# Norm sums of a decoder trunk: squares of four channel blocks added on GpSimd in fp32 before TensorE, and constants waited for at their first use

### What is the reference?

```python
def rms_norm(x, g):
    xf = x.astype(jnp.float32)
    y = xf * lax.rsqrt(jnp.mean(xf * xf, axis=-1, keepdims=True) + EPS)
    return (y * g.astype(jnp.float32)).astype(x.dtype)

def reference(x, p, ...):
    for i in range(DEPTH):                                  # DEPTH = 4, x is (8, 2048, 1024)
        h = rms_norm(x, norm_mix[i])
        x = x + mixer_block(h, w_in[i], ..., w_branch[i], w_out[i])   # four gated branches
        h = rms_norm(x, norm_mlp[i])
        x = x + jnp.square(jax.nn.relu(h @ w_up[i])) @ w_down[i]
        h = rms_norm(x, norm_ple[i])
        x = x + (p[i] @ w_ple[i]) * jax.nn.sigmoid(h @ w_ple_gate[i])
    return rms_norm(x, norm_final)
```

### What was edited?

The squares are kept in fp32, in 6 slots in place of 8 bf16 blocks. GpSimd adds them in pairs and the pairs in fours (three adds for a half of the channels), the last add writing bf16 into one of 4 slots; TensorE multiplies two such blocks by ones in place of eight. GpSimd's adds stand between its load issues in one program. The sums move from behind the second to behind the third output block, and the norm's application from blocks 3 to 7 to blocks 4 to 7. From the second layer on, the first projections run over two token tiles with the first pair of slabs before the next pair is used. SyncE holds the second token tile of x until the first weight slab has landed; GpSimd issues the first slabs once half of the first tile of x has landed; each constant is waited for at its first use. The last six of the 16 expansions of convolution weights on VectorE move in between the products of the next stage.

```diff
-N_SUMS = 1
-N_APPLY = {3: (0, 1), 4: (2, 3), 5: (4, 5), 6: (6,), 7: (7,)}
-P_SUMS = 1
-P_APPLY = {3: (0,), 4: (1, 2), 5: (3, 4), 6: (5, 6), 7: (7,)}
-A_ORDER = [(tt, c) for tt in range(TT) for c in range(4)]
+NSQ = 6
+NQS = 4
+N_SUMS = 2
+N_APPLY = {4: (0, 1), 5: (2, 3), 6: (4, 5), 7: (6, 7)}
+P_SUMS = 2
+P_APPLY = {4: (0, 1), 5: (2, 3), 6: (4, 5), 7: (6, 7)}
+A_FIRST = [(tt, c) for tt in range(TT) for c in range(4)]
+A_LATER = [(tt, c) for cp in (0, 2) for tt in (0, 1) for c in (cp, cp + 1)] + [(tt, c) for tt in (2, 3) for c in range(4)]
...
-    pv = Tb[:, 0:2 * S].rearrange("p (a b) -> p a b", b=S)
-    TB = Tb[:, 4096:4096 + NJ * TW].rearrange("p (j b) -> p j b", b=TW)
+    pv = G[:].rearrange("p c t -> p (c t)")[:, 2 * D:2 * D + 2 * S].rearrange("p (a b) -> p a b", b=S)
+    SQ = Traw[:, 0:NSQ * TW].rearrange("p (s b) -> p s b", b=TW)
+    QS = Tb[:, 2 * NSQ * TW:(2 * NSQ + NQS) * TW].rearrange("p (s b) -> p s b", b=TW)
...  # SyncE
+        q.wait_ge(*slab_landed("in", 0, 512))
         for tt in range(1, TT):
             e.dma_start(out=xT[:, tt, :, :], in_=xv[:, :, ts(tt)]).then_inc(*sig("x_in%d" % tt, 0, by=16))
...  # GpSimd
+        def quad(l, st, tt, h):
+            sq = [SQ[:, known.slot[("sq", l, st, tt, 4 * h + k)] if known else 0, :] for k in range(4)]
+            for k in (0, 2):
+                q.wait_ge(*at("sq", l, st, tt, 4 * h + k + 1))
+                e.tensor_tensor(out=sq[k], in0=sq[k], in1=sq[k + 1], op=ALU.add).then_inc(*sig("p_pair", l, st, tt, h, k // 2))
+            n = len(quads)
+            if n >= NQS:
+                q.wait_ge(*at("mm_ms", *quads[n - NQS]))
+            ...
+            q.wait_ge(*at("p_pair", l, st, tt, h, 1))
+            e.tensor_tensor(out=QS[:, n % NQS, :], in0=sq[0], in1=sq[2], op=ALU.add).then_inc(*sig("p_quad", l, st, tt, h))
...
+        for j in range(0, NJ // 2, 2):
+            q.wait_ge(*at("x_first%d" % j))
         load_in(0, 512)
         load_in(0, 0)
-        for j in range(0, NJ, 2):
+        quad(0, "mix", 0, 0)
+        for j in range(NJ // 2, NJ, 2):
             q.wait_ge(*at("x_first%d" % j))
         load_in(0, 512 + 256)
+        quad(0, "mix", 0, 1)
...  # the other quads stand between the load issues of their stages, for instance:
+            load_pg(0)
+            load_pg(1)
+            quads_of(l, "ple", range(TT - 1))
+            load_pg(2)
+            load_pg(3)
+            quad(l, "ple", TT - 1, 0)
...  # TensorE
         def norm_sums(l, st, tt):
             p = take("mm_ms", l, st, tt)
-            for j in range(NJ):
-                q.wait_ge(*at("sq", l, st, tt, j))
-                i = e.matmul(p[:], lhsT=ones[:], rhs=TB[:, j, :], start=(j == 0), stop=(j == NJ - 1))
+            for h in range(2):
+                q.wait_ge(*at("p_quad", l, st, tt, h))
+                i = e.matmul(p[:], lhsT=ones[:], rhs=QS[:, known.slot[("qs", l, st, tt, h)] if known else 0, :],
+                             start=(h == 0), stop=(h == 1))
...
         q.wait_ge(*at("const"))
-        q.wait_ge(*at("kconst"))
...  # ScalarE
-            if sq_sums[0] is not None:
-                q.wait_ge(*at("mm_ms", *sq_sums[0]))
+            n = len(sq_read)
+            if n >= NSQ:
+                q.wait_ge(*at(*sq_read[n - NSQ]))
...
-            e.activation(out=TB[:, j, :], in_=xT[:, tt, j, :], func=AF.Square).then_inc(*sig("sq", l, st, tt, j))
+            e.activation(out=SQ[:, n % NSQ, :], in_=xT[:, tt, j, :], func=AF.Square).then_inc(*sig("sq", l, st, tt, j))
...
-        q.wait_ge(*at("vecs0", 0))
+        e.activation(out=RS[:, 0, 0:1], in_=epsc[:, 0:1], func=AF.Square)
...  # VectorE
-        q.wait_ge(*at("rat"))
-        q.wait_ge(*at("eye"))
-        q.wait_ge(*at("kconst"))
...
-            for qd in range(len(A_ORDER) - A_CONV, NQ):
-                conv_weights(l, qd)
...
+            qd = 4 * TT - A_CONV
             for half in range(2):
                 for tt, c in tiles_of(half):
...
+                    if qd < NQ:
+                        conv_weights(l, qd)
+                        qd += 1
```

More of the change, by code:

```diff
@@ L106, with a_order @@
 FIRST = 2
+def a_order(l):
+    return A_FIRST if l == 0 else A_LATER
 def emit_program(known):
@@ L316, in load, with quads_of @@
             e.dma_start(out=dst, in_=src).then_inc(*sig("ring%d" % s, *key, by=16))
+        quads = []
+        def quad(l, st, tt, h):
[6 more added lines that the diff above has]
+                q.wait_ge(*at("mm_ms", *quads[n - NQS]))
+            quads.append((l, st, tt))
+            cnt.slot[("qs", l, st, tt, h)] = n % NQS
+            q.wait_ge(*at("p_pair", l, st, tt, h, 1))
+            e.tensor_tensor(out=QS[:, n % NQS, :], in0=sq[0], in1=sq[2], op=ALU.add).then_inc(*sig("p_quad", l, st, tt, h))
+        def quads_of(l, st, tiles):
+            for tt in tiles:
+                for h in range(2):
+                    quad(l, st, tt, h)
         def load_in(l, c0):
@@ L342, in pool_program @@
         e.dma_start(out=kc_sb[:], in_=cst_d[:, 0:384].rearrange("p (a b) -> p a b", b=128)).then_inc(*sig("kconst", by=16))
+        q.wait_ge(*at("x_in2", 0))
         load_params(0)
         for l in range(DEPTH):
[L345 to L352, removed]
+            load_in(l, 2048)
+            load_in(l, 2560)
+            if l == 0:
+                quads_of(l, "mix", range(1, TT))
+            else:
+                quad(l, "mix", TT - 1, 1)
+            load_in(l, 2048 + 256)
+            load_in(l, 2560 + 256)
             load_in(l, 1536)
@@ L369, in pool_program, with load_up, load_dn, load_pg @@
                 load(("out", l, jp), w_out_d[l, :, jp * 256:jp * 256 + 256].rearrange("(kc p) j -> p kc j", p=128), 256)
+            def load_up(fb, op):
+                c0 = fb * 1024 + op * 256
+                load(("up", l, fb, op), w_up_d[l, :, c0:c0 + 256].rearrange("(kc p) j -> p kc j", p=128), 256)
+            def load_dn(fb, jp):
+                src = w_dn_d[l, fb * 1024:(fb + 1) * 1024, jp * 256:jp * 256 + 256]
+                load(("dn", l, fb, jp), src.rearrange("(kc p) j -> p kc j", p=128), 256)
+            def load_pg(jp):
+                load(("pg", l, jp), w_pg_d[l, :, jp * 256:jp * 256 + 256].rearrange("(kc p) j -> p kc j", p=128), 256)
             for fb in range(4):
                 for op in range(NJ // 2):
-                    c0 = fb * 1024 + op * 256
-                    load(("up", l, fb, op), w_up_d[l, :, c0:c0 + 256].rearrange("(kc p) j -> p kc j", p=128), 256)
+                    if fb == 0 and op == 2:
+                        quads_of(l, "mlp", range(TT - 1))
+                    load_up(fb, op)
                 for jp in range(NJ // 2):
-                    src = w_dn_d[l, fb * 1024:(fb + 1) * 1024, jp * 256:jp * 256 + 256]
-                    load(("dn", l, fb, jp), src.rearrange("(kc p) j -> p kc j", p=128), 256)
+                    if fb == 0 and jp in (0, 2):
+                        quad(l, "mlp", TT - 1, jp // 2)
+                    load_dn(fb, jp)
                 if fb == 0:
@@ L382, in pool_program @@
                         load_params(l + 1)
-            for jp in range(NJ // 2):
-                load(("pg", l, jp), w_pg_d[l, :, jp * 256:jp * 256 + 256].rearrange("(kc p) j -> p kc j", p=128), 256)
+            load_pg(0)
[4 more added lines that the diff above has]
+            quad(l, "ple", TT - 1, 0)
+            if l + 1 < DEPTH:
+                load_in(l + 1, 512)
+                load_in(l + 1, 0)
+            quad(l, "ple", TT - 1, 1)
+            if l + 1 < DEPTH:
+                quads_of(l + 1, "mix", range(TT - 1))
+                load_in(l + 1, 512 + 256)
+                load_in(l + 1, 256)
+                quad(l + 1, "mix", TT - 1, 0)
+            else:
+                quads_of(DEPTH, "final", range(TT))
     def pe_program(e):
@@ L452, in ln_sums @@
         def ln_sums(l, p1, p2, qd):
+            q.wait_ge(*at("kconst"))
             q.wait_ge(*at("d_lnc", l, qd))
@@ L476, in pe_program @@
                 norm_sums(l, "mix", 0)
-            for tt, c in A_ORDER:
+            for tt, c in a_order(l):
                 end = tt == TT - 1 and c % 2 == 1
@@ L617, in act_program @@
         rs_read = []
-        sq_sums = [None]
+        sq_read = []
         def square(l, st, tt, j, x_ready):
-            if sq_sums[0] is not None:
-                q.wait_ge(*at("mm_ms", *sq_sums[0]))
+            n = len(sq_read)
+            if n >= NSQ:
+                q.wait_ge(*at(*sq_read[n - NSQ]))
+            sq_read.append(("p_pair", l, st, tt, j // 4, j % 4 // 2) if j % 2 else ("p_quad", l, st, tt, j // 4))
+            cnt.slot[("sq", l, st, tt, j)] = n % NSQ
             q.wait_ge(*x_ready)
-            e.activation(out=TB[:, j, :], in_=xT[:, tt, j, :], func=AF.Square).then_inc(*sig("sq", l, st, tt, j))
-            if j == NJ - 1:
-                sq_sums[0] = (l, st, tt)
+            e.activation(out=SQ[:, n % NSQ, :], in_=xT[:, tt, j, :], func=AF.Square).then_inc(*sig("sq", l, st, tt, j))
```

(20 more changed lines are left out.)

### Where does the old version spend its time?

One profiled execution on the slowest core, in us unless ns is written; L12 is line 12 of the kernel. 1 busy time (PEld: TensorE's weight loads), 2 busy tenths in 40 slices (PEclk: granted clock), 3 DMA queues, 4 the chain that ended last, 5 costly groups with the idle time before them and its releaser, 6 DMA issues.

```text
span 4872.5 us, 64520 instructions; the slowest of 8 cores (4855.4 to 4872.5 us)
## 1 busy us (share of the span) xinstructions
PE 4749.9 (97%) x22660; PEld 2200.0 (45%) x22660; DVE 2569.9 (53%) x3858; ACT 1387.5 (28%) x2299; POOL 288.6 (6%) x346
## 2 busy tenths in 40 slices
PE   3999999999999999999999999999999999999998
PEld 1544444444454444444445444444444544444443
DVE  1637655435662955434665385543474557554447
ACT  2332122114433123111434212311152421231125
POOL 0000001000000000000000000000000000000000
PEclk9999999999999999999999999999999999999999
DMA  5443244332443333433253334243335332433322
GB/s 102 70 71 45 31 101 62 39 40 35 99 75 64 44 78 57 58 39 40 44 121 68 44 40 100 36 57 40 40 66 99 67 44 35 100 52 40 39 31 78
DMA packets 372038, 291.12 MB, mean 60 GB/s; under 512 B 7568, under 2 KB 349200, under 8 KB 368656
## 3 DMA queue, kind: packets, MB, share of 16 engines
q0 software_dynamic: 316512, 176.55, 29.6%
q1 hardware_dynamic: 55216, 110.45, 6.7%
HBM read 413.16 MB, written 50.33 MB: 95 GB/s over the span
## 4 chain that ended last, share of the span: by engine, by line
PE 92%; DVE 3%; DMA 2%; ACT 1%; issue 1%; DVEq 0%; POOL 0%; SPq 0%; ACTq 0%; POOLq 0%
PE ps L410 50%; PE ps L467 23%; PE ps L449 9%; PE ps L550 2%; PE ps L561 2%; PE ps L501 1%; PE ps L418 1%; DVE hT_sb L781 1%; DMA ring_sb<-w_in 1%; DMA kconst_sb<-consts 1%; DVE TF_sb L1033 1%; PE ps L458 1%; PE ps L517 0%; DVE x_sb L781 0%; PE ps L604 0%
## 5 line engine op out<-in xcount | busy, mean ns | idle before, releaser
L410 PE MATMUL ps<-hT_sb,ring_sb 128*128 128x512 bf16 x12288 | 2781.5, 380 | 31.6 <-DVE T_sb L904 12.4
L410 PEld LDWEIGHTS ps<-hT_sb,ring_sb 128*128 128x128 bf16 x12288 | 1200.5, 98 | 1477.5 <-issue 48.7
L467 PE MATMUL ps<-M_sb,ring_sb 128*128 128x512 bf16 x5120 | 1112.2, 379 | 0.0
L467 PEld LDWEIGHTS ps<-M_sb,ring_sb 128*128 128x128 bf16 x5120 | 501.0, 98 | 604.1
L815 DVE TENSOR_TENSOR x_sb<-ps,x_sb 128x512 f32<-128x512 f32 x640 | 441.5, 690 | 577.9 <-PE ps L467 577.9
L736 ACT ACTIVATE TF_sb<-ps 128x512 f32<-128x512 f32 x512 | 305.9, 597 | 1234.1 <-PE ps L410 1230.8
L1012 DVE TENSOR_TENSOR M_sb<-ps,TF_sb 128x512 bf16<-128x512 f32 x512 | 352.7, 691 | 517.3 <-ACT TF_sb L736 517.3
L659 ACT ACTIVATE TF_sb<-ps 128x512 f32<-128x512 f32 x512 | 306.0, 598 | 979.4 <-PE ps L410 969.7
L804 DVE TENSOR_TENSOR TF_sb<-ps,TF_sb 128x512 f32<-128x512 f32 x384 | 264.7, 689 | 417.2 <-PE ps L449 280.7
L624 ACT ACTIVATE T_sb<-x_sb 128x512 bf16<-128x512 f32 x416 | 256.0, 628 | 362.3 <-DVE x_sb L815 210.3
L781 DVE SCALAR_TENSOR_TENSOR hT_sb<-x_sb,vecs_sb,RS_sb 128x512 bf16<-128x512 f32 x384 | 270.8, 744 | 91.5 <-ACT RS_sb L638 91.5
(11 more groups left out here) (95 smaller groups left out, 2318.8 us busy)
## 6 DMA issues: line engine op xcount, KB each, us to landing
ring_sb<-w_in POOLq DMA_DIRECT2D x128, 512.0 KB, 8.6
ring_sb<-w_up POOLq DMA_DIRECT2D x64, 512.0 KB, 5.9
ring_sb<-w_down POOLq DMA_DIRECT2D x64, 512.0 KB, 5.7
x_kept<-x_sb SPq DMA_DIRECT2D x12, 2048.0 KB, 9.9
x_sb<-x_kept SPq DMA_DIRECT2D x12, 2048.0 KB, 23.5
ring_sb<-w_branch POOLq DMA_DIRECT2D x32, 512.0 KB, 7.2
x_sb<-xT SPq DMA_DIRECT2D x7, 2048.0 KB, 28.4
a_moved<-G_sb SPq DMA_DIRECT2D x16, 512.0 KB, 9.1
```

The source lines that it names most:

```text
L410: i = e.matmul(p[:], lhsT=v[:, kc, half * 128:half * 128 + 128], rhs=hT[:, kc, ts(tt)], start=(kc == 0), stop=(kc == NJ - 1))
L467: i = e.matmul(p[:], lhsT=v[:, kc, (j % 2) * 128:(j % 2) * 128 + 128], rhs=Mb[:, kc, tt, :], start=(kc == 0), stop=(kc == NJ - 1))
```

### How fast was the old version?

| | us |
|---|---|
| Time before, median of 3 runs | 4870.99 (4870.73 to 5737.47) |
| The profiled execution, its own time | 4874.05 |
| Its span, first to last instruction, slowest core | 4872.5 |
| Spans of the 8 cores | 4855.4 to 4872.5 |
| TensorE matmuls busy (share of the span) | 4749.9 (97%) |
| VectorE busy | 2569.9 (53%) |
| ScalarE busy | 1387.5 (28%) |
| GpSimd busy | 288.6 (6%) |
| TensorE in the chain that ended last | 92% |

### What was expected?

The prediction took TensorE to bound the kernel, its matmuls busy for 97% of the span. From 4871 us it took 70 (matmuls), 30 (start) and 10 (convolution weights) and added 28 (waits and tail): 4789 us, range 4748 to 4832 us.

### What happened to the run time?

Slower: a run takes 1.3% more time than it did.

The changed kernel is slower. It took 4930.56, 4933.69 and 4937.73 us against 4870.73 and 4870.99 us of the kernel before: a ratio of 1.0128, 95% interval 1.0111 to 1.0145.

What follows compares the result with a forecast made beforehand.

Steps and rivals of the forecast that it cites:

- within 2% of the kernel before: Whole kernel: the outcome that its time changes by at most 2% either way, chance 0.58.
- TensorE bounds the kernel, so its work counts in full: Whole kernel: TensorE's matmuls are busy for 97% of the span, so whatever leaves its queue counts in full.
- 312 norm-sum matmuls less bring 70 us: Norm sums on TensorE: 416 matmuls become 104, and the 312 removed give 70 us.
- The start brings 30 us: Kernel start: first projection near 30 us, not 62.8; 30 us kept after first-layer norms lengthen by 2 to 4 us each.
- The burst of convolution weights gives back 10 us: VectorE before the short-convolution products: the burst costs 12.4 us; spread out, about 10 us come back.
- An add takes about 1.1 us: GpSimd's six adds per tile: some 1.1 us each, estimated as about 1.6 times VectorE's 0.69 us.
- Half a microsecond for each of 52 tile norms, 26 us in all: Norm sums: if VectorE and GpSimd hinder each other, sums wait for the last add, costing 26 us.
- A longer tail costs 2 us: Kernel's tail: it becomes longer and adds 2 us.
- The strongest way to the other side: All tile norms: adds and VectorE operations wait mutually, stalling TensorE 4 us each, 208 us; 4970 us, over 2% slower, chance 0.05.

### Why was the prediction wrong?

The forecast was 4789 us, range 4748 to 4832; the kernel took about 4934 us where the kernel before took 4871. The main cause: TensorE, which runs its program in a fixed order, waited 188.5 us for GpSimd's last add ahead of the norm sums, in 48 waits. Of these, 62.4 us in the first 130 us take the place of the wait for a constant that the change removed; the other 126.1 us, in 40 waits, are new. The granted clock fell with the waits from 0.997 to 0.985, and the matmuls that both kernels have took some 30 us longer. Waits and clock together are more than the 70 us of removed matmuls and what the start gained. That the time still lies within 2% of the kernel before, which had been given 0.58, is luck: it lies on the other side of it.

- **TensorE bounds the kernel, so its work counts in full.** Right. It was busy for 97% of the span before; and with GpSimd's adds taken out and the sums back on TensorE it was busy for 99% of 4814.6 us.
- **312 norm-sum matmuls less bring 70 us.** Right as a quantity of work, but only 33.5 us of TensorE's busy time (4749.9 to 4716.4) were seen: some 30 us went back as slower matmuls, and the 104 norm sums that were left took 41.9 us, 0.40 us each in place of 0.23, as they start behind waits.
- **The start brings 30 us.** Right without the adds: with the sums on TensorE, the fourth stage's first matmul of the first layer (spatial gating) starts 31 us earlier, at 463.7 in place of 495.1 us. In the changed kernel this term failed. That matmul starts at 483.6 us, 11.5 us earlier, of which some 5 us are the first layer's 24 removed matmuls; and in its first 130 us TensorE was idle for 70.1 us, where it was 75.6 us before. The 2 to 4 us allowed for each first-layer norm were too few. One wait there took 22.3 us and ended at 61.2 us: the second tile of x, now held back, landed at 46.6 us in place of 31.8, and GpSimd's own order put its adds behind a wait for the third tile, which landed at 53.3 us. With that order swapped the kernel took 4923 to 4925 us, 10 us less. ScalarE's waits for one of the six slots, 19.3 us in these first norms, lie partly on the same chain; no run changed them alone.
- **The burst of convolution weights gives back 10 us.** The wait of 12.4 us for the products is gone. Start, weights and the new order of the first slabs together gave 51 to 55 us (4816.14 and 4819.6 us with no adds on GpSimd, with the new and the old places of the sums), where 30 + 10 were forecast.
- **An add takes about 1.1 us.** Too low: the trace has 1.26 to 1.28 us for an add that VectorE does not disturb, and 1.39 to 1.40 us on average. The Trainium skill, "GPSIMD Engine Reference", section 3.1, gives about 2.6 cycles per element at 1.2 GHz for such an add, by which an estimate for 512 elements is 1.11 us, a fixed cost per instruction not counted. The same section of the Trainium skill gives a ratio to VectorE of 1.96 at 2048 elements. The trace's 1.27 us are 0.16 us above that estimate, and the ratio here is 1.27/0.69 = 1.84.
- **Half a microsecond for each of 52 tile norms, 26 us in all.** This is the step that failed. Without the four first-layer norms at the start, the wait was 126.1 us for 48 tile norms, 2.6 us each, five times as much; and the clock's 30 us were not in the sum at all. Two things had been left out or priced too low. First, the chain: behind the last square stand a pair add and, waiting for it, the last add, 3.1 us in the input stage (the per-layer input at the end of each layer), plus the signals between them. The change had moved the sums back by one output block only, the 8 or 10 matmuls that make 128 channels of a tile, 1.73 to 2.17 us. With the sums moved back by one block more the kernel took 4861 us, 73 us less. With the last add left out, so that TensorE sums four pair sums, it took 4847 us, 86 us less; a third of the adds is gone there too. Second, VectorE and GpSimd hinder each other: with the sums on TensorE, adds on GpSimd that no matmul waited for still cost 54 us (4870.69 us at the least against 4816.14 us), 9.6 us in each layer. In the first layer's input stage they bring back 7.0 us of TensorE's waits, where the changed kernel has 22.7 us: there the hindering is about a third, and the chain the rest.
- **A longer tail costs 2 us.** Too low: TensorE's last norm sum alone waited 9.1 us, where no wait for squares was longer than 2.3 us before.
- **The strongest way to the other side**, each add and each VectorE operation waiting for one another so that every norm stalls TensorE by 4 us, was given 5 in 100 and 4970 us. It came nearer to the time than the forecast did, but its mechanism was the smaller part of what happened: the larger part of the wait is the chain of two adds, which it does not name. VectorE's lag was readable before: it needs 2.1 of every 2.2 us in the input stage, so what slows it there arrives late at TensorE.

On the hindering itself the trace shows which operations suffer. With GpSimd adding beside them, VectorE's operations with both tensor inputs in SBUF went from 0.74 to 0.94 us (the norm, mean of 384) and from 0.69 to 0.89 us (the addition in the input stage), and GpSimd's adds from 1.27 to 1.40 us, while VectorE's operations with one input in PSUM stayed at 0.69 us. The Trainium skill, "SBUF — State Buffer", section "SBUF: two separate sides", says that VectorE and GpSimd share one pair of ports, that an operation of VectorE with two SBUF inputs or a GpSimd operation that reads SBUF holds it for the whole instruction, and that the other waits. The trace agrees: of the norm's 384 operations, the 162 that overlap an add took 1.21 us on average and the 222 others 0.74 us.

### What carries over to other kernels?

Work taken from the engine that bounds a kernel is worth its time only if what replaces it is finished when that engine arrives: count the chain behind the last input (here square, add, add: 4.3 us), with the lag of the engine ahead of it, against the distance to the place where the sum is read. If it is longer, move the reader further back or cut a link: here these brought 73 and 86 us, each more than the 70 us that the removed matmuls had cost. Both together were not run. And before adds go to GpSimd, look at whether VectorE is nearly full with two-input operations in the same stretch, since both then slow down. The fastest kernel here had no adds on GpSimd at all: 4816 us, against 4847 us for the best one with them.

### What did the runs show of the hardware?

- TensorE's clock fell with short waits. In the stretch 1200 to 1300 us, with waits for GpSimd of 4.6 to 6.4 us, the granted clock was 0.90 of the full 2.4 GHz, so part of the stretch was at 1.2 GHz; in the same stage without adds, with no wait, it was 1.00. Over the kernel the matmuls that stayed took some 30 us longer, on top of the waits.
- GpSimd's adds of 128x512 fp32 took 1.26 us at the least and up to 1.80 us beside VectorE; VectorE's norm of the same size, 0.73 us at the least and never over 0.75 us in the kernel before, took up to 2.42 us after.
- A VectorE operation that an add holds up shows as a longer record and not as idle time: 1.21 us beside an add and 0.74 us elsewhere for the norm, and 1.01 and 0.69 us for the addition in the input stage. The product of the input stage, with one input in PSUM, took 0.69 us beside an add and 0.68 us elsewhere.
